# Early gate units taken out of the K/V/U steps, the decode K pages begun later

## The chip, the cores and the metric

The kernel runs on all 8 cores of one Trainium2 chip, as one program on each core, with no exchange between them. Each core computes 64 of the 512 prompt positions and one of the eight decode sequences (4 new tokens). The time is that of the slowest core in device microseconds (us). A profiled execution gives, for one core, the span from its first to its last instruction. PE is the engine of the matrix products, ACT the one of the activation functions, DVE the vector engine, POOL the general one, and SP only issues DMA transfers.

## The reference

One step of a hybrid decoder layer, in float32. The input is normalised (RMS) and multiplied by one wide weight matrix, which gives u, q, k, v, a forget logit and two gates:

```python
z = rms_norm(x, norm_g) @ w_in
u, q, k, v, f_logit, gate_ssm, gate_att = split(z)
y_ssm = s5_branch(u, state)             # complex diagonal recurrence, gelu, a gated (GLU) product
y_att = attn(q, k, v, logf)             # prompt: causal; decode: 2048 cached positions in 16 pages + 4 new
merged = sigmoid(gate_ssm) * (y_ssm @ w_br_ssm) + sigmoid(gate_att) * (y_att @ w_br_att)
x = x + merged @ w_out
x = x + (silu(rms_norm(x) @ w_gate) * (rms_norm(x) @ w_up)) @ w_down
```

The two gates together have 4096 columns; the reference's output also holds the new k, v, log forget values and the states of the recurrence.

## The kernel before

**Units.** Every weight matrix is streamed once from memory in units of 128 x 1024 float32 (512 KB). SP loads a unit into a ring slot `w_raw` (L410), ACT rounds it to a high part `w_hi` (L426), DVE subtracts and gets the low part `w_lo` in place of the raw weights (L434), and PE multiplies with both. There are 464 units: 48 of K, V and U ("window" units, `window_product`, 48 products of 258 columns each, L458, as these cover all 516 tokens), and 416 ordinary ones (`product`, six products of 512 columns, L444, L445 and L448, over the core's own 68 tokens): 16 of q, 64 of the gates, 8 of the GLU, 16 + 16 of the two branches, 32 of the output projection, 176 of the FFN's two input matrices and 88 of its last.

**Order.** `unit_order` writes the order of the first part: the window steps m = 0 to 47 and, behind steps 33 to 37 (`Q_STEPS`), q units. Behind each of the steps 39 to 46 (`G_STEPS`) stand three gate units, 24 in all (`G_EARLY`). The 40 other gate units are "the rest": the loop over k = 0 to 39 in each engine's program. After it come GLU, branches, output and FFN. Eight gate units make one gate tile of 512 columns, which ACT then puts through the sigmoid (L921 for the early ones, L1004 in the rest).

**Rings.** From step 33 to the end of the window steps the raw ring has 6 slots, from the rest on 10 slots. A slot is loaded again as soon as PE has used its unit (semaphore `s_used`). Four of the ten slots lie in the window activations, and can first be loaded when window step 46 is used and the core's own columns are copied out (L964, L965). For `w_hi` there are 4 slots, 2 behind step 46, and 4 in the rest; the first rest unit takes the `w_hi` slot 0 again.

**What hangs on the rest's counter.** Inside the loop over k the other work is placed by constants: the transposes of the last v (k = 1) and of the new tokens' v (k = 3); the four head pairs of the prompt attention at k = 4, 13, 22 and 31 (scores L1325 and L1327, probabilities turned four units on, L1335, values six units on, L1344); the decode scores of the 16 K pages from `DEC_STEP`, one page every two units (L1356 for a group of four, L1361 for a page); the new tokens' scores at `NEW_STEP`; the recurrence's output (L1383) at k = 30 to 33.

**POOL.** In its own order POOL runs the recurrence (68 steps of L767, L769, L770), negates a table (L805), stores k and the states, then waits for the end of the window steps and gathers the pages with indirect DMAs (L813). The K pages lie in a ring of four, the V pages in one of six; a gather waits until PE has used the page before it in that slot.

Of the kernel before, what the change touches and what calls it, by code (L numbers as in the profile page):

```python
# [50 lines left out]
UD, UH, UF = KD // KU, KH // KU, KF // KU  # L51
UW = KD // KW
N_WIN, N_GATES, N_GLU, N_BR, N_OUT, N_FFN, N_DOWN = 24, 8, 2, 4, 4, 11, 4
Q_STEPS, G_STEPS = (33, 34, 35, 36, 37), tuple(range(39, 47))
Q_LAST, SMALL = Q_STEPS[-1], 3
G_EARLY = SMALL * len(G_STEPS)

# [58 lines left out]
CQ_STEP = 40  # L116
Y_STEP = 30
PAIR_STEP, PAIR_EACH = 4, 9
DEC_STEP = 5
NEW_STEP = 38  # L120
PROB_STEP = 2
DEC_GROUPS = N_PAGES // 4
K_RING, V_RING = 4, 6
# [48 lines left out]
def build(nc, a):  # L172
# [264 lines left out]
    def product(pe, n, bank, hi, lo, j, units):  # L437


        whi, wlo, out = w_hi[hi_slot[n]], w_lo[raw_slot[n]], ps[0:OWN, bank, 0:NT]  # L440
        pe.wait_ge(s_hi, n + 1)
        for kt in range(KU):
            cols = slice(kt * NT, (kt + 1) * NT)
            pe.matmul(out, hi(KU * j + kt), whi[:, cols], start=j == 0 and kt == 0, stop=False)  # L444
            pe.matmul(out, lo(KU * j + kt), whi[:, cols], start=False, stop=False)  # L445
        pe.wait_ge(s_lo, n + 1)
        for kt in range(KU):
            mm = pe.matmul(out, hi(KU * j + kt), wlo[:, kt * NT:(kt + 1) * NT], start=False,  # L448
                           stop=j == units - 1 and kt == KU - 1)
        mm.then_inc(s_used, 1)  # L450
# [29 lines left out]
    def tiles(t):  # L480

        return lambda kt: t[:, kt, :]
# [92 lines left out]
    s_cq, s_cqc = sem("c_q_spread"), sem("c_q_copied")  # L575
    s_gate, s_selp = sem("gates_ready"), sem("c_q_on_heads")
# [28 lines left out]
    with nc.Block() as block:  # L605
# [518 lines left out]
        def _(pe):  # L1124
# [68 lines left out]
            def turn_v(h):  # L1193

                pe.wait_ge(s_win, KV_TILE + h + 1)
                if h >= 2:
                    pe.wait_ge(s_vn, h - 1)
                else:
                    pe.wait_ge(s_kr, HEADS)
                for b in range(SEQ // P):  # L1200
                    mm = pe.transpose(ps[:, 6 + h % 2, b * P:(b + 1) * P], stage[:, h % 2, b * P:(b + 1) * P], ident[:, :])
                mm.then_inc(s_vtr, 1)
# [113 lines left out]
            def prompt_scores(pr):  # L1316

                bank = 2
                if pr:
                    pe.wait_ge(s_pm, pr)  # L1320
                else:
                    pe.wait_ge(s_win, N_WIN)
                pe.wait_ge(s_kn, HEADS)
                for e in range(2):
                    pe.matmul(ps[64 * e:64 * e + 64, bank, :], q_t[:, 2 * pr + e, 0:OWN_P], k_t[:, 2 * pr + e, 0:SEQ],  # L1325
                              start=True, stop=False, skip_group_check=True)
                pe.matmul(ps[:, bank, :], sel_p[:, pr, :, :].rearrange("p e n -> p (e n)"), neg_cum[:, 0:SEQ],  # L1327
                          start=False, stop=True, skip_group_check=True).then_inc(s_ps, 1)

            def prompt_turn(pr):  # L1330
                pe.wait_ge(s_pp, pr + 1)
                if pr:
                    pe.wait_ge(s_ppc, pr)
                for b in range(SEQ // P):
                    mm = pe.transpose(ps[:, 6, b * P:(b + 1) * P], prob[:, pr % 2, b * P:(b + 1) * P], ident[:, :])  # L1335
                mm.then_inc(s_ppt, 1)

            def prompt_values(pr):
                pe.wait_ge(s_ppc, pr + 1)
                pe.wait_ge(s_vn, HEADS)  # L1340
                for e in range(2):
                    h = 2 * pr + e
                    for b in range(SEQ // P):
                        mm = pe.matmul(ps[:, 7, h * OWN_P:(h + 1) * OWN_P], v_nat[:, h // 4, b, h % 4 * P:(h % 4 + 1) * P],  # L1344
                                       prob_t[:, b, 64 * e:64 * e + 64], start=b == 0, stop=b == SEQ // P - 1)
                mm.then_inc(s_ppv, 1)

            def decode_scores(p):

                gr, b = divmod(p, 4)  # L1350
                bank = 3
                if b == 0:

                    pe.wait_ge(*((s_dev, gr) if gr else (s_win, N_WIN)))
                    pe.wait_ge(s_d4, gr + 1)
                    pe.matmul(ps[:, bank, :], sel_row[:, :], decay_4[:, :, :].rearrange("p b n -> p (b n)"), start=True,  # L1356
                              stop=False, skip_group_check=True).then_inc(s_d4u, 1)
                pe.wait_ge(s_page[page_slot[p]], 16 * page_times[p])
                for h in range(HEADS):
                    r = slice(32 * (h % 4), 32 * (h % 4) + 32)  # L1360
                    mm = pe.matmul(ps[r, bank, b * P:(b + 1) * P], qz[:, h, :], page[page_slot[p]][:, h * P:(h + 1) * P],  # L1361
                                   start=False, stop=h >= HEADS - 4, skip_group_check=True)
                mm.then_inc(s_pgu, 1)

            def new_scores():

                pe.wait_ge(s_ppc, HEADS // 2)
                out = ps[:, 6, 0:DEC_SEQ]
                pe.matmul(out, sel_s[:, :], neg_cum[:, SEQ:T], start=True, stop=False, skip_group_check=True)
                for h in range(HEADS):  # L1370
                    r = slice(32 * (h % 4), 32 * (h % 4) + 32)
                    mm = pe.matmul(ps[r, 6, 0:DEC_SEQ], qz[:, h, :], k_t[:, h, SEQ:T], start=False, stop=h >= HEADS - 4,
                                   skip_group_check=True)
                mm.then_inc(s_dsc, 1)
# [14 lines left out]
            for k in range(N_GATES * UD - G_EARLY):  # L1389
                g, r = divmod(G_EARLY + k, UD)  # L1390
                if r == 0:
                    if g >= G_EARLY // UD + 2:
                        pe.wait_ge(s_gate, g - 1)
                    else:
                        pe.wait_ge(s_win, N_WIN - 1)
                product(pe, U_REST + k, g % 2, tiles(xo_hi), tiles(xo_lo), r, UD)
                if k == 1:
                    turn_v(HEADS - 1)
                if k == 3:

                    pe.wait_ge(s_gate, G_EARLY // UD)
                    for h in range(HEADS):
                        mm = pe.transpose(ps[0:DEC_SEQ, 4 + h // 4, (h % 4) * P:(h % 4 + 1) * P], v_s[:, h, :],
                                          ident[:, :])
                    mm.then_inc(s_vtr, 1)
                pr, at_k = divmod(k - PAIR_STEP, PAIR_EACH)
                if at_k == 0 and pr < 4:
                    prompt_scores(pr)
                if at_k == 4 and 0 <= pr < 4:
                    prompt_turn(pr)  # L1410
                if at_k == 6 and 0 <= pr < 4:
                    prompt_values(pr)
                p, at_k = divmod(k - DEC_STEP, 2)
                if at_k == 0 and 0 <= p < N_PAGES:
                    decode_scores(p)
                if k == NEW_STEP:
                    new_scores()
                if Y_STEP <= k < Y_STEP + 4:
                    sum_y(2 * (k - Y_STEP))
                    sum_y(2 * (k - Y_STEP) + 1)  # L1420
# [157 lines left out]
        def _(eng):  # L1578
# [273 lines left out]
            for k in range(N_GATES * UD - G_EARLY):  # L1852
# [18 lines left out]
                if at_k == 4 and 0 <= pr < 4:  # L1871
# [3 lines left out]
                    eng.tensor_copy(prob_t[:, :, :].rearrange("p b n -> p (b n)"), ps[:, 6, :]).then_inc(s_ppc, 1)  # L1875
                gr, at_k = divmod(k - DEC_STEP + 2, 8)
                if at_k == 0 and 0 <= gr < DEC_GROUPS:
# [3 lines left out]
                    else:  # L1881
# [3 lines left out]
                       .then_inc(s_d4, 1)  # L1885
                gr, at_k = divmod(k - DEC_STEP, 8)
                if at_k == 6 and 0 <= gr < DEC_GROUPS:
# [5 lines left out]
                    dve.also(eng.tensor_reduce(dec_max[:, gr:gr + 1], scores[:, cols], AX_X, ALU.max))  # L1893
                if k == NEW_STEP:
                    eng.wait_ge(s_dsc, 1)
# [253 lines left out]
```

## Time and profile before

| | us |
|---|---|
| time, three runs | 1089.66, 1091.51, 1091.85; median 1091.51 |
| profiled execution | 1100.29 |
| its span on the slowest core (core 1) | 1098.1 |
| spans of the eight cores | 1089.4 to 1098.1 |
| PE, DVE, ACT, POOL busy | 1023.7, 781.4, 606.6, 314.3 |

The profile is of core 1 and of one execution, 8.8 us longer than the median run. Times in views are from the span's start. "Busy" of PE is modelled from the starts of its products, so a PE that is busy for 99% can still be paced by its data. An idle time stands in brackets with what ended it.

### The profile page before, as it was taken

How to read it: one execution, taken by the hardware profiler on the slowest of the kernel's cores; microseconds unless marked ns; L12 is line 12 of the kernel's file. 1: busy time of each engine (PE TensorE's matmuls, PEld its weight loads, DVE VectorE, ACT ScalarE, POOL GpSimd, SP SyncE). 2: the span in 40 equal slices, each digit the busy share in tenths (PEclk: the TensorE clock that was granted, in tenths of full speed). 3: DMA queues.
4: the chain of work that ended last, by engine and by line, in shares of the span. 5: the costliest groups of instructions: out<-in, count | busy, mean ns of one | idle time of the engine just before them, and what ended most of it. 6: DMA issues, size and time to landing. Idle time of an engine off the chain costs nothing.

```text
span 1098.1 us, 15987 instructions; the slowest of 8 cores (1089.4 to 1098.1 us)
## 1 busy us (share of the span) xinstructions
PE 1023.7 (93%) x6196; PEld 693.9 (63%) x6196; DVE 781.4 (71%) x993; ACT 606.6 (55%) x737; POOL 314.3 (29%) x513
## 2 busy tenths in 40 slices
PE   5899999999989998799888998999999999999998
PEld 4799999999868885445554554544544444444443
DVE  5977778655765547376665987887877778777776
ACT  5513343323443436355764777776766666666665
POOL 2684440465998888221140000000000000000000
PEclk9989999999999999799899999999999999999999
DMA  8412140323764559999999999999999999999996
GB/s 271 155 61 78 59 134 22 88 78 110 219 194 155 185 203 276 260 314 292 302 294 325 319 325 334 323 331 325 330 331 322 335 320 338 324 324 334 323 334 215
DMA packets 75451, 270.63 MB, mean 246 GB/s; under 512 B 10140, under 2 KB 10308, under 8 KB 74540
## 3 DMA queue, kind: packets, MB, share of 16 engines
q1 hardware_dynamic: 68976, 251.12, 70.6%
q0 software_dynamic: 5248, 18.22, 5.7%
q8 instruction: 49, 0.80, 0.3%
q10 hardware_dynamic: 1152, 0.28, 0.1%
q14 instruction: 26, 0.21, 0.1%
HBM read 268.40 MB, written 1.18 MB: 245 GB/s over the span
## 4 chain that ended last, share of the span: by engine, by line
PE 37%; DMA 31%; POOL 14%; DVE 9%; ACT 5%; issue 4%; SPq 0%; POOLq 0%; ACTq 0%; DVEq 0%
DMA w_raw<-w_up 17%; PE ps L458 15%; DMA w_raw<-w_down 8%; PE ps L448 6%; DVE w_lo L434 6%; POOL h_prod L767 5%; PE ps L444 5%; PE ps L445 4%; POOL h_t L769 4%; POOL hs L770 4%; ACT w_hi L426 3%; DMA x_raw<-x_t 2%; DMA page<-cache_v,idx 2%; PE ps L1175 1%; DMA w_raw<-w_out 1%
## 5 line engine op out<-in xcount | busy, mean ns | idle before, releaser
L434 DVE TENSOR_TENSOR w_lo<-w_raw,w_hi 128x1024 fp32r<-128x1024 f32 x464 | 570.6, 1237 | 274.4 <-ACT w_hi L426 268.4
L426 ACT ACTIVATE w_hi<-w_raw 128x1024 fp32r<-128x1024 f32 x464 | 489.3, 1059 | 442.2 <-PE ps L458 133.5
L458 PE MATMUL ps<-xn_hi,w_hi 128*128 128x258 f32 x768 | 163.4, 295 | 2.9 <-DVE stage L1731 2.9
L458 PE MATMUL ps<-xn_lo,w_hi 128*128 128x258 f32 x768 | 158.3, 288 | 0.0
L444 PE MATMUL ps<-w_hi,x_hi 128*68 128x512 f32 x352 | 140.5, 399 | 5.0 <-ACT w_hi L426 4.4
L445 PE MATMUL ps<-w_hi,x_lo 128*68 128x512 f32 x352 | 138.4, 393 | 0.0
L458 PEld LDWEIGHTS ps<-xn_hi,w_hi 128*128 128x128 f32 x768 | 123.5, 195 | 6.7 <-DVE stage L1731 3.1
L458 PEld LDWEIGHTS ps<-xn_lo,w_hi 128*128 128x128 f32 x768 | 122.4, 195 | 0.2
L448 PE MATMUL ps<-w_lo,x_hi 128*68 128x512 f32 x352 | 115.9, 410 | 6.4 <-DVE w_lo L434 1.4
L458 PE MATMUL ps<-xn_hi,w_lo 128*128 128x258 f32 x768 | 100.9, 284 | 0.0
L458 PEld LDWEIGHTS ps<-xn_hi,w_lo 128*128 128x128 f32 x768 | 96.4, 190 | 0.4 <-issue 0.4
L448 PEld LDWEIGHTS ps<-w_lo,x_hi 128*68 128x68 f32 x352 | 39.6, 138 | 67.5 <-DVE w_lo L434 58.2
L444 PEld LDWEIGHTS ps<-w_hi,x_hi 128*68 128x68 f32 x352 | 48.5, 138 | 51.1 <-ACT w_hi L426 19.1
L444 PE MATMUL ps<-w_hi,h_hi 128*68 128x512 f32 x176 | 70.3, 399 | 1.1 <-ACT w_hi L426 1.0
L445 PE MATMUL ps<-w_hi,h_lo 128*68 128x512 f32 x176 | 69.2, 393 | 0.0
L445 PEld LDWEIGHTS ps<-w_hi,x_lo 128*68 128x68 f32 x352 | 48.6, 138 | 26.4
L448 PE MATMUL ps<-w_lo,h_hi 128*68 128x512 f32 x176 | 58.4, 413 | 3.0
L767 POOL TENSOR_TENSOR h_prod<-hs,coef 128x128 f32<-128x128 f32 x66 | 50.2, 761 | 5.2
L769 POOL TENSOR_TENSOR h_t<-h_prod 128x64 f32<-128x64 f32 x68 | 43.5, 640 | 5.3
L448 PEld LDWEIGHTS ps<-w_lo,h_hi 128*68 128x68 f32 x176 | 18.9, 138 | 35.5 <-DVE w_lo L434 32.4
L770 POOL TENSOR_TENSOR hs<-h_t,hs 128x64 f32<-128x64 f32 x68 | 38.8, 570 | 5.3
L444 PEld LDWEIGHTS ps<-w_hi,h_hi 128*68 128x68 f32 x176 | 24.2, 138 | 25.4 <-ACT w_hi L426 9.1
(392 smaller groups left out, 1273.2 us busy)
## 6 DMA issues: line engine op xcount, KB each, us to landing
w_raw<-w_up SPq DMA_DIRECT2D x176, 512.0 KB, 12.7
w_raw<-w_down SPq DMA_DIRECT2D x88, 512.0 KB, 12.8
w_raw<-w_gate SPq DMA_DIRECT2D x64, 512.0 KB, 6.2
w_raw<-w_kvu SPq DMA_DIRECT2D x48, 512.0 KB, 5.2
w_raw<-w_out SPq DMA_DIRECT2D x32, 512.0 KB, 8.4
w_raw<-w_q SPq DMA_DIRECT2D x16, 512.0 KB, 5.0
w_raw<-w_br_ssm SPq DMA_DIRECT2D x16, 512.0 KB, 8.6
w_raw<-w_br_att SPq DMA_DIRECT2D x16, 512.0 KB, 6.4
```

The source lines that it names most:

```text
L426: act.activation(w_hi[hi_slot[n]][:, :], w_raw[s][:, :], ACT.Copy).then_inc(s_hi, 1)
L434: eng.tensor_tensor(w_lo[s][:, :], w_raw[s][:, :], w_hi[hi_slot[n]][:, :].bitcast(F32), ALU.subtract)\
L444: pe.matmul(out, hi(KU * j + kt), whi[:, cols], start=j == 0 and kt == 0, stop=False)
L445: pe.matmul(out, lo(KU * j + kt), whi[:, cols], start=False, stop=False)
L448: mm = pe.matmul(out, hi(KU * j + kt), wlo[:, kt * NT:(kt + 1) * NT], start=False, stop=j == units - 1 and kt == KU - 1)
L458: mm = pe.matmul(ps[:, bank + half, 0:HT], w[:, kt * P:(kt + 1) * P], x[:, s * KW + kt, half * HT:(half + 1) * HT], start=first, stop=last ...
L767: step(pool, pool.tensor_tensor(h_prod[:, :, :, :], x.unsqueeze(1).broadcast_to([P, 2, 2, STILES]), coef[:, :, :, :], ALU.mult))
L769: step(pool, pool.tensor_tensor(h_t[:, :, :], h_prod[:, :, 0, :], h_prod[:, :, 1, :], ALU.add))
L770: step(pool, pool.tensor_tensor(hs[:, :, :, t], h_t[:, :, :], hs[:, :, :, t], ALU.add))
L1175: mm = pe.matmul(ps[:, 5, m * 16 * BLOCKS:(m + 1) * 16 * BLOCKS], pw_nat[:, w % 2, s, g, :, :].rearrange("p c n -> p (c n)"), u_nat[:, w / ...
```

## The change

No gate unit is left behind the window steps, so all 64 are in the rest, whose loop now runs over k = 0 to 63. The first K page stands behind k = 26 instead of k = 5, and the new tokens' scores behind k = 58 instead of 38. The transposes at k = 3 wait for the copy of the decode rows (`s_cqc`), which was before covered by a wait for the early gates. The constants of the head pairs (k = 4, 13, 22, 31) and of the recurrence's output (k = 30 to 33) stay.

```diff
-Q_STEPS, G_STEPS = (33, 34, 35, 36, 37), tuple(range(39, 47))
+Q_STEPS, G_STEPS = (33, 34, 35, 36, 37), ()
...
-DEC_STEP = 5
-NEW_STEP = 38
+DEC_STEP = 26
+NEW_STEP = 58
...
                 if k == 3:
 
-                    pe.wait_ge(s_gate, G_EARLY // UD)
+                    pe.wait_ge(s_cqc, 1)
```

## Rows read from the trace of the kernel before

**Rows 1.** The page's 40 slices of 27.5 us: busy share of the DMA engines in tenths.
```profile
DMA  8412140323764559999999999999999999999996
```

**Rows 2.** Busy us of each engine by stretch, then clock, DMA share, GB/s.
```profile
337.60:420.50 82.90, 82.78 (x556) 68.99 (x555) 44.56 (x48) 36.84 (x36) 73.91 (x115) 1.00 0.59 205
447.00:600.00 153.00, 135.51 (x1158) 77.90 (x1158) 93.45 (x115) 88.61 (x106) 31.48 (x29) 0.96 0.96 303
640.00:980.00 340.00, 327.25 (x1337) 166.19 (x1336) 272.26 (x250) 238.01 (x250) 0.00 (x0) 1.00 1.00 329
```

**Rows 3.** Waits of PE over the span: total us, times, longest.
```profile
PE ps L1361 <- DMA page<-cache_k,idx: 12.8, 1, 12.8
PE ps L1443 <- DMA page<-cache_v,idx: 5.5, 7, 1.2
PE ps L1335 <- DVE prob L1870: 3.8, 2, 2.6
```

**Rows 4.** Timeline of PE: start us, us, instructions, idle time before in brackets.
```profile
335.53 2.09 PE L458 MATMUL ps<-xn_hi,w_lo 128*128 128x258 f32 x16
...
420.47 0.60 PE L1201 MATMUL ps<-ident,stage 128*128 128x128 f32 x4
...
422.28 0.39 PE L444 MATMUL ps<-w_hi,xo_hi 128*68 128x512 f32 x1
...
423.66 0.60 PE L1201 MATMUL ps<-ident,stage 128*128 128x128 f32 x4
...
429.23 1.08 PE L1325 MATMUL ps<-k_t,q_t 128*64 128x512 f32 x4
...
431.29 0.45 PE L444 MATMUL ps<-w_hi,xo_hi 128*68 128x512 f32 x1
...
447.36 1.08 PE L1361 MATMUL ps<-page,qz 128*32 128x128 f32 x16 [12.80 <-DMA page<-cache_k,idx]
...
449.29 0.63 PE L444 MATMUL ps<-w_hi,xo_hi 128*68 128x512 f32 x1
...
502.04 0.66 PE L1335 MATMUL ps<-ident,prob 128*128 128x128 f32 x4 [2.55 <-DVE prob L1870]
...
506.03 1.89 PE L1344 MATMUL ps<-prob_t,v_nat 128*128 128x64 f32 x16
...
510.09 0.64 PE L1361 MATMUL ps<-page,qz 128*32 128x128 f32 x16
...
535.25 0.39 PE L444 MATMUL ps<-w_hi,y_hi 128*68 128x512 f32 x1
```

**Rows 5.** The chain that ended last, 425 to 450 us: start us, us, what.
```profile
429.37 2.77 POOL c_t L805
...
436.17 11.14 DMA page<-cache_k,idx
```

**Rows 6.** Groups of POOL and DVE, first of 320:340, then of 380:400 us.
```profile
L770 POOL TENSOR_TENSOR hs<-h_t,hs 128x64 f32<-128x64 f32 x11 | 6.8, 614 | 0.9
L434 DVE TENSOR_TENSOR w_lo<-w_raw,w_hi 128x1024 fp32r<-128x1024 f32 x4 | 5.2, 1308 | 10.2 <-ACT w_hi L426 10.2
...
L770 POOL TENSOR_TENSOR hs<-h_t,hs 128x64 f32<-128x64 f32 x9 | 4.1, 458 | 0.7
L434 DVE TENSOR_TENSOR w_lo<-w_raw,w_hi 128x1024 fp32r<-128x1024 f32 x8 | 10.1, 1257 | 9.8 <-ACT w_hi L426 9.7
```

**Rows 7.** Group L434 of DVE, 337.6 to 429.2 us.
```profile
L434 DVE TENSOR_TENSOR w_lo<-w_raw,w_hi 128x1024 fp32r<-128x1024 f32 x35 | 44.8, 1289 | 41.6 <-ACT w_hi L426 41.5
```

**Rows 8.** Weight loads of 404:440, 490:505 and 690:790 us, with their time to landing.
```profile
L410 SPq DMA_DIRECT2D w_raw<-w_gate x16: 327/328/740, 404.1 to 432.9; - x16
DMA to landing us min/median/max: 4.5/8.8/14.7
...
DMA to landing us min/median/max: 5.9/7.7/9.3
...
DMA to landing us min/median/max: 10.9/12.7/13.6
```

## The prediction

> **What bounds the kernel now.** I read the slices of the page first: the DMA engines are half idle up to about 430 us and busy in every slice behind it [rows 1]. The stretches say it finer. While early gate units stand behind the window steps, 337.6 to 420.5 us, DVE and ACT are half idle, the DMA moves 205 GB/s, and PE is busy for 82.78 of 82.90 us: this stage is PE's. From 640 to 980 us the DMA share is 1.00 at 329 GB/s: this stage is the DMA's. From 447 to 600 us the share is 0.96, but the rate only 303 GB/s [rows 2]. The share alone would call that stretch DMA-bound too. The time from a load's issue to its landing decides: in the FFN 12.7 us, near the ring's whole turn (10 units of 1.59 us), between 490 and 505 us only 7.7 us [rows 8], while a turn of the ring takes some 25 us there (34 units from 447.4 to 535.3 us are 2.6 us each [rows 4]). The weights lie ready, and PE paces this stretch. Its longest wait is one: 12.8 us for the first K page [rows 3], at k = 5. The chain leads from it over the page's transfer, 11.14 us, to POOL, which ended the recurrence at 429.2 us and had a table and two stores to do before it gathered at 436.2 us [rows 5].
>
> So there are three accounts: PE's up to about 600 us, POOL's recurrence for the first page, and the DMA's bytes from the moment that they are behind. The end is the DMA's: a gain of PE counts only as far as the DMA can use it.
>
> **PE up to the first page.** An ordinary unit takes PE 1.38 us (422.28 to 423.66 [rows 4]). 24 of them leave the window steps: 24 x 1.38 = 33.1 us, all on the path, as PE has no gap there [rows 2]. The transposes behind the last window product then start at 420.5 - 33.1 = 387.4 us instead of 420.5. The first rest unit now starts worse. Before, three gate units stood between step 46 and step 47, and it found its `w_hi` slot free; now this slot is step 47's own, so ACT and DVE must round and subtract behind step 47. That is one ACT operation of about 1.06 and one DVE operation of 1.26 us (the rows of L434 [rows 6]), of which some 1.2 us show; lower bound 0, upper bound 2.4. Unit k = 0 ends at 390.3 us.
>
> Up to the first page PE then does 26 more units, 35.9 us; the transposes behind k = 1 and 3, about 1.2 us (0.4 and 0.8, estimates from the L1201 row and its doubled number of products); three pair scores of 2.06 us (429.23 to 431.29), three turns of 0.45 and two value sums of about 1.8 [rows 4], together 11.1 us. Sum: 390.3 + 35.9 + 1.2 + 11.1 = 438.5 us. Waits come on top. A turn waits for the softmax of its pair, which goes through ACT and DVE between the units' splits: 1.28 us for the second pair (3.8 less 2.55 [rows 3, 4]) and 2.55 us for the third. One and two K pages lay in those intervals and helped to fill them, 0.58 us each (the 0.64 row less the overlap [rows 4]); they go, so the waits are 1.9 and 3.7 us, and for the first pair, which had the 12.8 us wait as its cover, I take the second's 1.9. With 7.5 us PE is at the first page at 446 us; bounds 438.5 (no wait shows) and 451 (waits of 12 us). I take 447, as a wait of 3.7 us may cost a little clock: behind the 12.8 us wait the clock of the whole stretch was below full, and a product took 0.63 us instead of 0.39 until about 453 us, some 2.6 us lost [rows 4]. That loss goes with the wait.
>
> **POOL and the first page.** POOL waits for nothing that is moved, but it is slowed by DVE. With 4 splits in 20 us it made 11 steps of the recurrence, with 8 splits 9 [rows 6]: 11 s + 4 c = 20 and 9 s + 8 c = 20 give s = 1.54 us for a step and c = 0.77 us for each split. From 337.6 us to its end there were 35 splits [rows 7]; in the changed kernel I count 9 of windows and about 20 of rest units (k = 16 at 425 us, plus the ring of four), so 6 fewer, 4.6 us; the two pairs' DVE work takes about 1 back. The recurrence ends near 425.6 us, the gather goes out near 432.5, and with a landing of 9 to 12 us (11.14 before [rows 5]) the page is there at 441.5 to 444.5 us, ahead of PE. The 12.8 us wait is gone, but its place in time is filled: PE is at the first page at 447 us, against 447.36 before.
>
> The Trainium skill, page "SBUF — State Buffer", section "SBUF: two separate sides", has the rule behind this: a DVE operation with two SBUF inputs and a GpSimd operation lock each other out of one port pair for the whole instruction. By that rule, the trace agrees: 0.77 us of delay per 1.26 us split.
>
> **PE behind the first page.** Before: 447.36 to 535.25 us, 87.9 us, to the end of the gates [rows 4]. The changed kernel has 37 units left instead of 34, +4.1 us; of pair work a value sum and one pair (6.1 us) instead of a turn, a value sum and three pairs (15.1), -9.0 us; the clock's 2.6 us and the waits' 3.8 us [rows 3] go. The pages, the recurrence's output and the new scores stay the same. 87.9 + 4.1 - 9.0 - 2.6 - 3.8 = 76.6 us: PE alone would begin the GLU at 523.6 us, 11.7 us earlier. Behind that, to 600 us, its work is the same as before, and so is every wait but that for V pages (5.5 us [rows 3]).
>
> **What the DMA makes of it.** State at 447 us, in blocks of 512 KB. Before: 40 gate units issued, the last near 432.9 us and landed some 14.7 us later [rows 8]; of four pages the first has landed and the others in part: about 41.4 blocks. Changed: PE has used 27 units, so 37 are issued and 35 landed, plus four pages: 39. The DMA is 2.4 blocks behind, 1.26 MB, at 329 GB/s 3.8 us. This is the debt for not loading gates behind the window steps. What can pay it is the slack from 447 to 600 us: (329 - 303) x 153 us = 3.98 MB = 12.1 us [rows 2]. PE now asks for more than 329 GB/s (37 loads and 17 page-size transfers, 28.3 MB in 76.6 us = 370 GB/s), so the DMA is nearly always asked. 12.1 - 3.8 = 8.3 us is the most that the end can gain by bytes, 11.7 + 0.4 by PE. I take 80% of the slack, since serial places stay (the wait for the softmax of the decode scores, V pages asked in bursts): 9.7 - 3.8 = 5.9 us. In the profiled execution 1100.29 - 5.9 = 1094.4; the profiled one lies 8.8 us above the median run, and the gain is the same in both: 1091.5 - 5.9 = 1085.6, so 1085.5.
>
> The capacity is the soft number. The Trainium skill, page "HBM Reference", section "Specifications (TRN2)", gives two cores that share a memory domain about 358 GB/s each. The trace shows 329 in its steadiest stretch and differs from it; with 358 the slack would be 23 us and PE's 12 us would be the gain, 1079.5.
>
> **The two other edits.** The wait at k = 3 for `s_cqc` costs nothing: it is given at step 40, some 45 us earlier. If it were late, the transposes and the unit behind them would stand. The new scores at k = 58 keep their distance to the end of the gates (five units instead of one, so the softmax of the decode scores is if anything earlier): 0, bounds -1 and +1 us.
>
> **Rivals.**
>
> *PE's whole gain arrives* (12 us, 1079.5). For it: pages and weights together have moved in single stretches faster than 329. Against: PE would need 370 GB/s for 77 us.
>
> *The gain is used up* (1091). PE reaches the first page only at 451 us or its page lands that late, or half of the slack is used (6.1 - 3.8 = 2.3 us), each taking 3 to 4 us. For it: three softmax waits now stand bare in front of the page. Against: POOL's slower work is given 15 us of cover.
>
> *The debt stays* (slower, 1096). The mechanism: 303 GB/s with page gathers mixed in is already what the DMA can carry, so nothing is regained between 447 and 600 us, and 2.4 blocks are paid at the end, 3.8 us; PE's waits for V pages grow by about 1 us. The same comes out of the plain account of the move: 24 units cost 24 x 1.59 = 38.3 us in the DMA's stage and free 33.1 us in PE's, +5.2. It decides where the mixed rate is under 303 + 1.26 MB / 153 us = 311 GB/s. For it: a DMA share of 0.96 [rows 2]. Against: the landing time of 7.7 us [rows 8].
>
> *The change does not remove the wait.* If the softmax waits are hidden, PE is at k = 26 at 438.5 us, and with a page as late as before it waits 8.9 us. The page's time is then 447.4 and the forecast is the same, so this shares its number.
>
> **How the numbers follow.** Forecast 0.50 (1085.5, own range 1081 to 1089), PE's whole gain 0.12, used up 0.16, slower 0.22. What a measurement of this kernel can tell from no change is about 0.2%, 2.2 us. Faster by more: 0.50 + 0.12 = 0.62; the same: 0.13 of the "used up" case, whose last 0.03 falls on the slower side, 0.22 + 0.03 = 0.25. The range leaves out 0.1 on each side: 1078 to 1096.5.
>
> **What would show it.** Right: the transposes behind the last window product near 387; the 12.8 us wait for the first K page gone or under 3 us, and its product at 447 +- 4; three softmax waits of 2 to 4 us before it; the first GLU unit at 524 to 530; 447 to 600 us at 320 GB/s or more, landing times above 10 us already there. Wrong: a rate that stays at 303 to 311 GB/s with long landing times (the debt stays), a first page after 451, PE waiting for weights before k = 26, or a DMA share below 0.97 behind 450 us with PE at its splits.

## The result, and the profile after

Over five runs each the changed kernel took 1098.54 us (median) against 1091.85 us of the kernel before: a ratio of 1.0059, 95% interval 1.0043 to 1.0075. It is 6.7 us slower; 1085.5 was forecast, and of the rivals "the debt stays" (1096) is the nearest. Two of the changed kernel's five runs, 1128.89 and 1131.96 us, were in a slower state with a lower granted clock on one die; the ratio, and every ratio below, is of the other runs alone.

The page of the changed kernel, its slowest core, 40 slices of 27.4 us:

```profile
span 1096.3 us, 15986 instructions; the slowest of 8 cores (1086.6 to 1096.3 us)
...
DMA  9422130213662288889989999999999999999996
```

The profiled execution of before on which the prediction rests took 1100.29 us. The unchanged kernel, run again among the experiments, gives a profile of an ordinary execution (1090.63 us), and from here on "before" is that one. The windows of core 3 are the same stretches in both kernels. The columns are: us, busy time (instructions) of PE, PEld, DVE, ACT and POOL, granted clock, DMA share, GB/s. First before (660 to 980 us is the FFN):

```profile
387.00:447.00 60.00, 47.98 (x296) 36.19 (x294) 33.07 (x33) 26.91 (x28) 49.71 (x69) 0.92 0.76 232
447.00:490.00 43.00, 39.96 (x290) 22.85 (x290) 25.73 (x31) 22.45 (x23) 8.64 (x8) 0.91 0.93 301
505.00:550.00 45.00, 40.26 (x379) 24.78 (x377) 30.01 (x45) 29.32 (x35) 8.35 (x8) 0.92 0.92 290
660.00:980.00 320.00, 307.72 (x1274) 160.00 (x1273) 259.73 (x237) 226.98 (x236) 0.00 (x0) 1.00 1.00 333
447.00:600.00 153.00, 135.01 (x1156) 77.71 (x1157) 93.16 (x115) 88.60 (x106) 30.38 (x29) 0.95 0.93 304
```

Then the changed kernel (with one more stretch, 550 to 565 us), which answers to [rows 2]:

```profile
337.60:388.00 50.40, 50.40 (x419) 50.25 (x419) 13.13 (x23) 7.41 (x7) 43.08 (x94) 1.00 0.28 93
387.00:447.00 60.00, 55.10 (x248) 31.79 (x246) 44.48 (x47) 40.09 (x43) 38.50 (x44) 0.94 0.87 273
447.00:490.00 43.00, 39.02 (x393) 23.35 (x392) 27.40 (x38) 23.88 (x26) 7.16 (x7) 0.92 0.85 282
505.00:550.00 45.00, 35.42 (x214) 17.63 (x212) 25.87 (x28) 23.32 (x24) 8.18 (x8) 0.91 0.99 334
550.00:565.00 15.00, 13.05 (x99) 8.73 (x99) 8.40 (x10) 12.21 (x21) 1.73 (x2) 0.80 0.78 269
660.00:980.00 320.00, 308.29 (x1270) 159.03 (x1269) 258.70 (x238) 226.74 (x237) 0.00 (x0) 1.00 1.01 331
447.00:600.00 153.00, 130.43 (x1108) 72.94 (x1107) 91.64 (x105) 84.78 (x100) 30.08 (x29) 0.93 0.93 311
```

Read them downward. During the window steps the DMA now moves 93 GB/s. Behind them, from 387 to 447 us, it moves more than before (273 against 232), but what was left out is not made up. From 447 to 490 us it moves less than before, with a share of 0.85: slack that PE does not use. From 505 to 550 us it is at its limit, 334 GB/s with a share of 0.99, while PE falls to 35.42 of 45 us. From 550 to 565 us there is slack once more. The FFN, 660 to 980 us, runs at the same rate as before.

PE's waits of core 3 from 387 to 600 us, the four largest (engine, line, what it waited for: us in total, times, longest), before:

```profile
PE ps L1361 <- DMA page<-cache_k,idx: 12.9, 1, 12.9
PE ps L1443 <- DMA page<-cache_v,idx: 4.6, 4, 1.8
PE ps L1464 <- ACT new_sc L1039: 4.2, 1, 4.2
PE ps L1335 <- DVE prob L1870: 3.8, 2, 2.6
```

and changed, answering to [rows 3]:

```profile
PE ps L1335 <- DVE prob L1870: 8.0, 3, 4.0
PE ps L444 <- ACT w_hi L426: 6.6, 5, 2.3
PE ps L1464 <- ACT new_sc L1039: 4.4, 1, 4.4
PE ps L1443 <- DMA page<-cache_v,idx: 4.0, 4, 1.2
```

The wait for the first K page, 12.9 us, is gone. The softmax waits have grown from 3.8 to 8.0 us, and 6.6 us of waiting for units' weights are new in this stretch. Softmax and weights make 14.6 us now, where the page and the softmax made 16.7 before: of the 12.9 us removed, 10.8 have come back under other names. Two waits for DVE's evaluation of the page scores, 2.2 us together (`scores`, L1890), are new as well.

The places where this shows, in PE's order of time (start, us, instruction, wait before it), answering to [rows 4]:

```profile
388.17 0.60 PE L1201 MATMUL ps<-ident,stage 128*128 128x128 f32 x4
...
389.63 0.41 PE L444 MATMUL ps<-w_hi,xo_hi 128*68 128x512 f32 x1 [0.86 <-ACT w_hi L426]
...
451.31 1.11 PE L1335 MATMUL ps<-ident,prob 128*128 128x128 f32 x4 [3.98 <-DVE prob L1870]
452.21 1.91 PE L1356 MATMUL ps<-decay,sel_row 128*128 128x512 f32 x2
454.06 1.08 PE L1361 MATMUL ps<-page,qz 128*32 128x128 f32 x16
...
502.64 0.65 PE L1361 MATMUL ps<-page,qz 128*32 128x128 f32 x16
506.13 0.64 PE L1361 MATMUL ps<-page,qz 128*32 128x128 f32 x16
...
531.89 0.45 PE L444 MATMUL ps<-w_hi,xo_hi 128*68 128x512 f32 x1 [1.26 <-ACT w_hi L426]
...
537.96 0.42 PE L444 MATMUL ps<-w_hi,y_hi 128*68 128x512 f32 x1 [1.60 <-ACT w_hi L426]
...
542.53 0.69 PE L444 MATMUL ps<-w_hi,y_hi 128*68 128x512 f32 x1 [2.27 <-ACT w_hi L426]
...
551.33 0.37 PE L1464 MATMUL ps<-ident,new_sc 128*4 128x128 f32 x1 [4.39 <-ACT new_sc L1039]
```

`w_hi` is what ACT rounds out of a loaded unit, so the trace names ACT as the releaser. Two of ACT's own rows in the same stretch say what ACT waited for:

```profile
521.66 1.06 ACT L426 ACTIVATE w_hi<-w_raw 128x1024 fp32r<-128x1024 f32 x1 [2.32 <-DMA w_raw<-w_gate]
...
541.42 1.06 ACT L426 ACTIVATE w_hi<-w_raw 128x1024 fp32r<-128x1024 f32 x1 [3.60 <-DMA w_raw<-w_glu]
```

The weights are late, from some 515 to 545 us. Four of the five waits of L444, 5.7 of the 6.6 us, fall in there; the fifth is the 0.86 us at 389.63 us, which is the lag of the first rest unit and no shortage. Issue to landing of the changed kernel's weight loads (min/median/max), for loads issued in 475 to 490, 505 to 520, 520 to 535 and 550 to 565 us, answering to [rows 8]:

```profile
DMA to landing us min/median/max: 5.6/7.8/8.9
...
DMA to landing us min/median/max: 11.9/14.5/18.5
...
DMA to landing us min/median/max: 17.5/20.2/21.6
...
DMA to landing us min/median/max: 3.9/5.1/6.7
```

The queue is short, then very long, then short again within 75 us.

**The bytes.** Rate times length of consecutive windows on core 3, in MB:

```
                0:387   387:447   447:516   516:550   550:600    sum to 447
before          50.2     13.9      20.7      10.1      15.7       64.1
changed         44.7     16.4      20.8      11.3      15.6       61.1
K pages at 9    50.4     13.8      22.5      10.8      16.5       64.2
```

At 447 us the changed kernel is 2.98 MB behind (from the unrounded windows; 9.0 us at 331 GB/s). To 600 us it regains 1.06 MB, nearly all of it between 516 and 550 us. What is left, 1.92 MB, is 5.8 us at 331 GB/s, near the 6.7 us by which the kernel is slower. In the mean of the eight cores it is 2.88 MB behind at 447 us and 2.18 MB at 600 us, 6.6 us. The third row is the experiment that only puts the K pages at the 9th unit, below.

### The profile page after: what moved, and what is told of

Its sections match the earlier page's. It is cut to its first block, busy times and chain, and to the rows that moved or that the text cites. A ratio compares the mean times of both kernels' runs of the same rounds, so it can differ in the third digit from the quotient of the medians.

```text
span 1096.3 us, 15986 instructions; the slowest of 8 cores (1086.6 to 1096.3 us)
## 1 busy us (share of the span) xinstructions
PE 1031.0 (94%) x6196; PEld 710.0 (65%) x6196; DVE 781.5 (71%) x993; ACT 603.6 (55%) x736; POOL 297.3 (27%) x513
## 3 DMA queue, kind: packets, MB, share of 16 engines
HBM read 268.40 MB, written 1.18 MB: 246 GB/s over the span
## 4 chain that ended last, share of the span: by engine, by line
PE 56%; DMA 27%; DVE 9%; ACT 4%; issue 2%; SPq 0%; POOL 0%; POOLq 0%; ACTq 0%; DVEq 0%
PE ps L458 22%; DMA w_raw<-w_up 13%; PE ps L448 10%; PE ps L444 9%; DMA w_raw<-w_down 8%; PE ps L445 8%; DVE w_lo L434 5%; ACT w_hi L426 3%; DMA w_raw<-w_glu 2%; DMA x_raw<-x_t 2%; DMA page<-cache_v,idx 1%; PE ps L1175 1%; DMA w_raw<-w_kvu 1%; PE ps L1361 1%; PE ps L1189 1%
## 5 line engine op out<-in xcount | busy, mean ns | idle before, releaser
L434 DVE TENSOR_TENSOR w_lo<-w_raw,w_hi 128x1024 fp32r<-128x1024 f32 x464 | 570.2, 1239 | 258.5 <-ACT w_hi L426 251.6
L444 PE MATMUL ps<-w_hi,x_hi 128*68 128x512 f32 x352 | 142.1, 404 | 3.9 <-ACT w_hi L426 3.6
L445 PE MATMUL ps<-w_hi,x_lo 128*68 128x512 f32 x352 | 140.7, 400 | 0.0
L448 PEld LDWEIGHTS ps<-w_lo,x_hi 128*68 128x68 f32 x352 | 43.4, 141 | 56.5 <-DVE w_lo L434 39.3
L444 PEld LDWEIGHTS ps<-w_hi,x_hi 128*68 128x68 f32 x352 | 49.6, 141 | 45.9 <-ACT w_hi L426 15.9
L444 PE MATMUL ps<-w_hi,h_hi 128*68 128x512 f32 x176 | 70.1, 398 | 1.1 <-ACT w_hi L426 1.0
L444 PE MATMUL ps<-w_hi,xo_hi 128*68 128x512 f32 x128 | 53.6, 419 | 2.7 <-ACT w_hi L426 2.6
L445 PE MATMUL ps<-w_hi,xo_lo 128*68 128x512 f32 x128 | 51.9, 405 | 0.0
L767 POOL TENSOR_TENSOR h_prod<-hs,coef 128x128 f32<-128x128 f32 x66 | 43.7, 662 | 5.2
L448 PE MATMUL ps<-w_lo,xo_hi 128*68 128x512 f32 x128 | 41.9, 410 | 0.4
L448 PEld LDWEIGHTS ps<-w_lo,h_hi 128*68 128x68 f32 x176 | 20.2, 138 | 31.9 <-DVE w_lo L434 26.0
## 6 DMA issues: line engine op xcount, KB each, us to landing
w_raw<-w_down SPq DMA_DIRECT2D x88, 512.0 KB, 12.6
w_raw<-w_br_ssm SPq DMA_DIRECT2D x16, 512.0 KB, 10.8
```

What stands on the lines that cost most here:

```text
L434: eng.tensor_tensor(w_lo[s][:, :], w_raw[s][:, :], w_hi[hi_slot[n]][:, :].bitcast(F32), ALU.subtract)\
L767: step(pool, pool.tensor_tensor(h_prod[:, :, :, :], x.unsqueeze(1).broadcast_to([P, 2, 2, STILES]), coef[:, :, :, :], ALU.mult))
```

## The experiments

The milestones of all kernels, means over the eight cores in us:

```
                 recurrence  first K page  first GLU   first branch-
                 ends        product       unit        attention unit
before             425.9       443.8        532.3        594.1
changed            413.9       450.4        534.3        601.0
move only          409.2       420.9        544.1        606.9
K pages at 9       429.4       449.6        530.5        591.7
16 early gates     418.5       444.1        532.1        596.0
changed, K at 20   412.9       434.4        537.0        597.6
changed, turn 6    415.7       453.9        538.9        605.3
```

From the last column to the end of a core's span it is 489.9 to 491.4 us in the mean in every one of them. What the change does is settled at about 600 us.

The account in bytes, which core 3 gave above for two kernels, over all eight cores (means in MB, from the same profiles). "Behind" is what is missing against the kernel before at 600 us, in us at 331 GB/s; the last column is the measured difference, the ratio less 1 of 1091.8 us:

```
                 to 447   447:600   behind at 600      measured
before            65.01    47.07       0               0
changed           62.12    47.77     2.18    6.6 us    +6.4 us
move only         59.67    48.28     4.12   12.5 us   +14.6 us
K pages at 9      64.00    48.88    -0.80   -2.4 us    -5.1 us
16 early gates    62.50    49.15     0.43    1.3 us    +3.6 us
changed, K at 20  61.85    49.05     1.18    3.6 us    +3.2 us
changed, turn 6   61.80    46.65     3.62   10.9 us   +11.7 us
```

All of these kernels need the same bytes, and from 660 to 980 us each moves 106.3 to 106.6 MB in the mean. So what one is behind at 600 us stays. The table says where the time is lost; why it is lost is for the edits to say.

**The kernel before, unchanged.** No edit.

> The kernel before once more, unchanged, for a profile of an ordinary execution: the profile read for the prediction lay 8.4 us above the median. Theory A (the DMA's debt): 1092 us, and the loads of the output projection are issued some 5 us earlier than in the changed kernel, with the same rate behind that. Theory B (the slower time comes from behind 660 us, from the rate of the loads in the FFN): those loads start together and the rate in 660 to 980 us differs.

Measured: 1091.79 us, ratio 1.0002 (0.9991 to 1.0013). Its profile spans 1088.4 us where the one of the prediction spans 1098.1. As the first theory had it, the loss lies ahead of the FFN: the branch-attention units start 6.9 us earlier than in the changed kernel (594.1 against 601.0), and the FFN runs at the same rate (106.5 MB from 660 to 980 us in both, in the mean). The profile matters for one step more: its first K page product comes at 443.8 us in the mean.

**The move of the gates alone.** On the changed kernel:

```diff
-DEC_STEP = 26
-NEW_STEP = 58
+DEC_STEP = 5
+NEW_STEP = 38
```

> The gate units are taken out of the window steps as in the changed kernel, but the K pages stay at k = 5 and the new scores at k = 38. Both theories: PE is at k = 5 near 401 us and waits there until the recurrence has ended and the page has landed, near 430 us, some 30 us, with the ring of weights full. Theory A: 1098.5 plus what the DMA stands idle, 20 to 28 us: 1118 to 1127. Were the 8 us of softmax waits the whole loss (theory B), the stall would take their place and the time would be 1110.

Measured: 1106.12 us, ratio 1.0134 (1.0116 to 1.0153). Both numbers missed, on the good side. The debt's own number, 1118 to 1127, missed by 12 us and more; the nearer one, 1110, came from the theory that the softmax waits were the whole loss. The wait stood where both theories wanted it, but shorter than the 30 us expected:

```profile
PE ps L1361 <- DMA page<-cache_k,idx: 21.4, 1, 21.4
```

POOL's recurrence ended 16.7 us earlier than before (409.2 against 425.9), so its page came earlier too. The softmax waits are back at 3.8 us (mean of the cores), as before, and the kernel is still the slowest of all: without early gates it is slow with the grown softmax waits or without them. In bytes it is 5.33 MB behind at 447 us. What follows: of the two parts of the change, taking the gate units away costs 14.3 us by itself, and moving the K pages and new scores to 26 and 58 gives 7.6 back.

**The K pages moved alone.** On the kernel before:

```diff
-DEC_STEP = 5
-NEW_STEP = 38
+DEC_STEP = 9
+NEW_STEP = 39
```

> The kernel before with the 24 early gate units, K pages from k = 9 instead of 5 and the new scores at k = 39 instead of 38. PE has four more units and one softmax turn, 6 us, to do while it waited 12.8 us for the first page; the wait falls to about 6 us, and the first page stays at 447 us. Theory A (PE paces 447 to 600 us in the kernel before and the DMA has slack there): 3 to 6 us faster, 1087. Theory B (the DMA sets the end already from 447 us): no change, 1092.

Measured: 1086.19 us, ratio 0.9953 (0.9938 to 0.9969): faster than both kernels, the fastest of all that compute the whole, and near the 1087 expected of a stretch that PE paces. On core 3 the page wait is gone here too (in the mean of the cores it is 3.2 us, from 10.3):

```profile
443.96 0.64 PE L1361 MATMUL ps<-page,qz 128*32 128x128 f32 x16 [0.32 <-DMA page<-cache_k,idx]
```

From 447 to 600 us the DMA moves 325 GB/s on this core against 304 before and 311 in the changed kernel. Core 3 is one of the early cores in this profile (its span is 1078.8 us), so its 3.2 MB more than before overstate the gain. Cores 4 and 5 had a lower mean granted clock (0.962 and 0.957; the others 0.984 to 0.992). Over the other six, 65.00 MB are moved by 447 us, as before (65.11), and 48.88 against 47.09 MB from 447 to 600 us: 1.79 MB more, 5.4 us at 331 GB/s, for 5.6 us measured. The 12.9 us wait was worth removing, and PE's time did turn into bytes, with no debt to pay. On core 3 the softmax waits grew here too, to 8.2 us, in the fastest kernel of all.

**A smaller dose.** Two instead of three gate units behind each of the eight steps, on the kernel before, with K pages at 12 and new scores at 45:

```diff
-Q_LAST, SMALL = Q_STEPS[-1], 3
-G_EARLY = SMALL * len(G_STEPS)
+Q_LAST, SMALL, G_SMALL = Q_STEPS[-1], 3, 2
+G_EARLY = G_SMALL * len(G_STEPS)
...
-            order += [("gate", g + k) for k in range(SMALL)]
-            g += SMALL
+            order += [("gate", g + k) for k in range(G_SMALL)]
+            g += G_SMALL
...
-DEC_STEP = 5
-NEW_STEP = 38
+DEC_STEP = 12
+NEW_STEP = 45
```

> 16 early gate units, two behind each of the steps 39 to 46, K pages from k = 12, new scores at k = 45 (48 rest units). Theory A: the debt goes with the number of units taken out, a third of 6.5 us, and part of the wait for the first page is filled: 1090 to 1094. Theory B (it is the bare softmax waits in front of the first page that cost): one to two of three lie in front of it, 1094 to 1097.

Measured: 1095.13 us, ratio 1.0033 (1.0020 to 1.0046), above the fastest kernel by 8.9 us. The time lies in the range of the second theory (1094 to 1097, the softmax waits), not in that of the debt. With eight gate units fewer behind the window steps, and the page at 12, the kernel is slower than before although its first page is in time (444.1 against 443.8 us). The bytes show a debt of 2.51 MB at 447 us, nearly that of the changed kernel (2.88), though 8 units were moved where the changed kernel moves 24: the debt does not go with the number of units. From 447 to 600 us the cores move 321 GB/s in the mean (330 on core 3, the earliest core of that profile) and regain 2.08 MB, all but 1.3 us of it; 3.6 us were measured. The softmax waits are 8.5 us and those for V pages 6.0 (means; 3.8 and 2.5 before). How much of the rest is theirs was not tried.

**The shortage taken away.** The last 30 gate units and the 8 GLU units load, round and split 32 of their 128 rows, on the kernel before and on the changed one:

```diff
+    def rows(n):
+        return slice(0, P // 4) if U_GLU - 30 <= n < U_BRS else slice(0, P)
...
-        sp.dma_start(w_raw[s][:, :], src).then_inc(s_landed[s], 16)
+        r = rows(n)
+        sp.dma_start(w_raw[s][r, :], src[r, :]).then_inc(s_landed[s], 16)
```

and the same rows in ACT's rounding and DVE's subtraction. PE's products stay whole; the other 96 rows hold what an earlier unit left there. 15 MB less are loaded, and PE's instructions are the same. ACT's rounding and DVE's subtraction take as long on 32 rows as on 128 (1.06 against 1.06 us, 1.21 against 1.23 us, medians from 500 to 530 us on core 3), so it is the DMA alone that has less to do.

> The kernel before, with a quarter of the rows loaded and split in the last 30 gate units and the 8 GLU units (the other rows keep what an earlier unit left, so the products are made with other weights); PE's instructions are the same. This frees the DMA of 15 MB where the changed kernel was found short of weights. The kernel before was paced by PE there, so both theories expect little: 1086 to 1092, only the V pages' waits (5 us) may go.

> The changed kernel with the same 38 units shortened in the same way. Theory A (its DMA runs short of weights from about 515 to 546 us): with the shortage gone PE's own account shows; it had 84 us from the first page to the GLU and should have 77, so the GLU starts near 527 us instead of 534 and the whole is 6 to 10 us faster than the changed kernel, 1088 to 1092 or under, equal to or faster than the shortened kernel before. Theory B (the order of the work on PE itself is worse): it stays 6 us slower than the shortened kernel before.

Measured: before 1087.41 us, ratio 0.9960 (0.9947 to 0.9973); changed 1084.81 us, ratio 0.9934 (0.9912 to 0.9957). Both agree with the first theory, the second by more than it asked. The lighter loads give the kernel before some 5 us and the changed one 13.7. With the bytes out of the way the changed kernel is the faster, by 2.6 us (the two ratios' intervals just touch). Its softmax waits are all still there:

```profile
PE ps L1340 <- DVE prob L1875: 8.0, 3, 4.0
```

(L1340 is L1335 of the changed kernel, five lines on.) This is the strongest evidence for the account: what slows the changed kernel is weights that come late between the first K page and the GLU, and neither PE's own order nor the softmax waits by themselves. On core 3 PE goes from the page (453.0) to the first GLU unit in 78.4 us; the groups of the GLU's first product (count, duration ns min/median/max, first and last start) show where they begin, in the changed kernel with lighter loads:

```profile
L449 PE MATMUL ps<-w_hi,y_hi x16: 388/394/478, 531.4 to 547.3; 128*68 128x512 f32 x16
```

and before with lighter loads:

```profile
L449 PE MATMUL ps<-w_hi,y_hi x16: 388/392/774, 526.4 to 546.0; 128*68 128x512 f32 x16
```

The changed one starts them 5.0 us later and runs through them in 15.9 us where before takes 19.6. So on this core PE's order alone does not bring the GLU sooner; in the mean of all cores it begins at 528.5 against 529.5 us, and the branch-attention units at 587.6 against 591.6.

**The K pages a little earlier, gates left out.** On the changed kernel:

```diff
-DEC_STEP = 26
+DEC_STEP = 20
```

> The changed kernel with the K pages from k = 20 instead of 26; the new scores stay at k = 58. The gathers were issued near 422 us and the pages lay ready some 15 us before k = 26. Theory A: the DMA carries the pages while it has room (274 GB/s up to 447 us) and not where it is short; PE waits at most 3 us at k = 20; 3 to 6 us faster than the changed kernel, 1093 to 1096. Theory B: PE's work is the same and only moved, 1098.

Measured: 1095.49 us, ratio 1.0029 (1.0012 to 1.0045), 3 us better than the changed kernel and inside what was expected. Core 3:

```profile
447.00:490.00 43.00, 38.73 (x377) 22.83 (x375) 27.61 (x39) 23.86 (x27) 6.62 (x7) 0.92 0.91 314
...
447.00:600.00 153.00, 133.87 (x1102) 75.63 (x1100) 94.11 (x107) 89.93 (x108) 27.49 (x27) 0.94 0.96 320
```

With the pages begun earlier the first stretch takes 314 instead of 282 GB/s and the whole 320 instead of 311. In the mean of the cores the kernel is 1.18 MB behind at 600 us where the changed one is 2.18: 1.0 MB, 3.0 us at 331 GB/s, and 3 were measured.

**The softmax waits given more room.** On the changed kernel, the turn of a pair at the sixth unit instead of the fourth and its values at the eighth, on PE and DVE:

```diff
-                if at_k == 4 and 0 <= pr < 4:
-                    prompt_turn(pr)
...
+                    prompt_turn(pr)
+                if at_k == 8 and 0 <= pr < 4:
```

> The changed kernel with each pair's turn six units behind its scores instead of four and the value sums eight instead of six. The three waits for the softmax (8.0 us) have two units more to hide behind, so PE is at the first page 6 to 8 us earlier, near 443 us. Theory A: up to there the DMA is not short, so all of it comes back, 4 to 7 us faster than the changed kernel, 1092 to 1095. If the shortage of weights later sets the time by itself, whatever time PE arrives at the page: 1098.

Measured: 1102.85 us, ratio 1.0107 (1.0083 to 1.0131): 4.3 us slower than the changed kernel where a gain was expected. The wait moved instead of going. Core 3:

```profile
415.06 2.00 PE L1344 MATMUL ps<-prob_t,v_nat 128*128 128x64 f32 x16 [2.62 <-DVE prob_t L1875]
...
453.56 2.05 PE L1356 MATMUL ps<-decay,sel_row 128*128 128x512 f32 x2 [4.67 <-DVE decay L1883]
455.54 1.08 PE L1361 MATMUL ps<-page,qz 128*32 128x128 f32 x16
```

PE no longer waits at the turn (L1335) but at the values for the copied `prob_t`, and before the first page for the decay factor, since DVE's work for the pair now stands ahead of the decay's. The first page is 3.5 us later in the mean, the end 4.3; at 600 us 1.44 MB more are missing than in the changed kernel, 4.4 us.

**What was not tried.** Spreading the prompt pairs and the recurrence's output over more units of the rest, so that a kernel without early gates asks the DMA evenly, was not run. Whether it would pay the debt stays open; so does the K page position between 5 and 12 with all early gates, of which only 9 was run.

## Why the prediction was wrong, step by step

*24 units leave the window steps, 33.1 us.* Right. The transposes behind the last window product start at 388.17 us, forecast 387.4. The lag of k = 0 is 0.86 us of wait, forecast 1.2.

*The softmax waits.* Right: 2.0, 2.0 and 3.98 us, forecast 1.9, 1.9 and 3.7.

*POOL.* Right in direction, wrong in size, with no effect on the time. The recurrence ends 12.0 us earlier in the mean (425.9 to 413.9); 3.6 were forecast. The count was wrong: from 337.6 us to the end of the recurrence there were 20 splits on core 3 against 36 before (35 on core 1 [rows 7]), 16 fewer and not 6, and at the price of 0.77 us 16 x 0.77 = 12.3 us. The price fits here, but is no more than an estimate: with "K pages at 9" core 3 had 31 splits, 5 fewer, for which it gives 3.9 us, and the recurrence ended 8.6 us earlier. I had counted the splits of the rest up to 425 us, but each split that goes ends the recurrence earlier, ahead of the next ones. Its page was ready long before PE.

*The first K page, 447 us.* Missed by 3.4 us in the mean and 7 on core 3 (454.06). Three terms were too small on core 3. The transposes start 0.8 us late. The decay product L1356 in front of the page, 1.91 us, was not in the sum. And the clock's loss was set at 1 us and did not go with the long wait. The granted clock was 0.50, the 1.2 GHz level, from 410 to 412 us and from 430 to 432 us, each soon after a softmax wait of 2.0 us. It was 0.50 again from 451.3 to 456.5 us, behind the wait of 3.98 us. An ordinary product took 0.63 us there instead of 0.39 and the first page product 1.08 instead of 0.65. Up to the page that is some 9 us at half speed, so an estimated 4.5 us lost. With the decay product at full clock (an estimate of 0.95 us) and softmax waits 0.5 us over the forecast, the sum is 0.8 + 0.95 + 4.5 + 0.5 - 1 = 5.8 of the 7 us. The rest stays open.

The forecast also compared with a number of another core and execution: 447.36 us was the slowest core of a long execution. The slowest core of the ordinary one has 447.6 us too (core 0), and the mean over its cores is 443.8. So the first page is not 0.4 us earlier, but 6.6 us later in the mean, and 5.3 on core 3 (448.8 to 454.1).

*PE behind the page, 76.6 us.* Right for PE alone: 78.4 us in the kernel with lighter loads. With whole loads core 3 needs 83.9; before it was 87.9. Of the forecast gain of 11.3 us, 4.0 came, and 5.5 more (83.9 - 78.4) were there for PE but waited for the DMA.

*What the DMA makes of it.* This step failed, in two terms: the debt was set too small, and the slack that should pay it was set far too large.

The debt was set at 2.4 blocks, 1.26 MB, 3.8 us. It is 2.98 MB, 5.7 blocks, 9.0 us. Of gate units 36 had been issued by 447 us on core 3 against 40 before (forecast 37 and 40). The larger part is what was still in flight, which I had guessed from landing times. Of 37 issued units I took 35 as landed. On core 3 SP's queue, which carries the weights, had moved 57.31 MB by 447 us against 61.79 before: 8.5 blocks fewer, with only 4 fewer issued, so with all 40 landed before, some 31.5 were here. Pages give 2.8 blocks back, as four had landed instead of a part of them. The plain account under the rival "the debt stays" (24 x 1.59 us against 24 x 1.38) gave +5.2 and came nearest. It leaves out both the larger debt and what was regained, so its closeness is in part luck.

The slack was to be used to 80%, since PE asks for 370 GB/s in the mean and the DMA would be "nearly always asked". The mean hid a very uneven demand. From 447 to 490 us PE frees slots slowly (the recurrence's output, a pair and the lowered clock lie there) and the DMA moves 282 GB/s at a landing time of 7.8 us. Then the pages come with two units between them: 3.49 us (502.64 to 506.13) for three blocks of 512 KB, 451 GB/s. The ring of ten absorbs that for some 12 us; then the DMA gives 334 GB/s, and PE stands for weights 5.7 us in all. Behind that comes the softmax of the decode scores, which nothing shortens, 4.39 us with the ring full and the DMA down to 269 GB/s. Regained: 1.06 MB of 3.2 needed for the forecast on core 3, 0.70 MB or 2.1 us in the mean of the cores. Slack before and after a shortage can't be carried into it. In the mean, then, the debt was 8.7 us (2.88 MB) and not 3.8, and the slack gave 2.1 us and not 9.7: together 4.9 + 7.6 = 12.5 us, about the distance of 12.6 us from the forecast gain of 5.9 to the loss of 6.7. That the slack is lost to uneven demand is shown in part: begun at k = 20, the pages let the same stretch carry 1.28 MB more. An even order was not run.

*The rivals.* "The debt stays" had the sign and nearly the number, but its mechanism does not hold: it claimed that 303 to 311 GB/s is what the DMA can carry with pages mixed in. The changed kernel moved 334 with pages mixed in, and 16 early gates 321 over the whole stretch in the mean (330 on core 3). The debt stays for want of demand at the right time, not for want of capacity. "PE's whole gain arrives" fell at the same place. The wait removed was for its part real, as "K pages at 9" shows: what paid was to fill the wait, and to leave the gate units where they kept an idle DMA at work.

*The two other edits.* No row of PE's waits names the giver of `s_cqc`: 0, as forecast. The new scores' wait is 4.4 us against 4.2: 0, as forecast.

The Trainium skill, page "HBM Reference", section "Specifications (TRN2)", gives about 358 GB/s a core for two cores on one memory domain, as an effective figure. The steady stretches of these runs differ from it: 331 and 333 GB/s in the FFN on core 3, and of mixed traffic at most 335 over 45 us (505 to 550) and 343 over 34 us (516 to 550), both on core 3 with the K pages at 20. So the measured figure decided the size of the debt in time.

## What to carry to other kernels

A filler unit in front of a wait has two sides: the engine time it costs there and the transfer it lets run while the DMA is idle. Price both before moving it; if the DMA bounds a later stage, bytes not moved in the idle stage come back at that stage's rate. Check the debt by rate times length of consecutive windows and the demand in pieces of some 20 us: the ring of ten slots here evened out some 12 us of too high a demand. And if a wait stands alone, first move what waits: four units later gave 5.6 us here, with all else left as it was.

## What the runs showed of the hardware that was not expected

The DMA's busy share does not say whether it is the limit. From 505 to 550 us it was 0.92 at 290 GB/s before, 0.99 at 334 in the changed kernel, and 0.88 at only 251 with lighter loads. Landing times did tell: 7.8 against 14.5 and 20.2 us.

POOL's recurrence is very sensitive to what DVE does beside it. It is the same 68 steps in both kernels:

```profile
L770 POOL TENSOR_TENSOR hs<-h_t,hs x68: 353/362/1432, 282.1 to 416.8; 128x64 f32<-128x64 f32 x68
```

In the changed kernel they end at 417.2 us on core 3, and in the kernel before at 430.9; the median of this operation is 362 ns in both, so the difference lies in the slowed ones (up to 1432 ns). That DVE's splits are their cause is inferred from their absence, not tried by itself. The effect was worth nothing in the changed kernel, since POOL had been given cover; with the pages left at 5 it brought the first page forward.

A shortened wait did not give its clock back. Behind the wait of 12.9 us (435.9 to 448.8) the granted clock was 0.50, the 1.2 GHz level, until 454.0 us and 1.00 from 454.5; behind the wait of 3.98 us (447.3 to 451.3) it was 0.50 until 456.5 us and 1.00 from 457. That is more than 5 us of slow products in either. The length of the wait did not tell it alone: with lighter loads the same wait of 3.98 us was followed by a product at full speed (L1340, 0.66 us), and the clock was low, 0.54 to 0.61, only from 452 to 456 us.
